# Output projection of the 32 halo tokens: the two halves of w_out's columns, one after the other before, in turn and in two partition ranges after

**Trace summary.** One profiled execution on the slowest core, in us unless ns is written; L12 is line 12 of the kernel. 1 busy time (PEld: TensorE's weight loads), 2 busy tenths in 40 slices (PEclk: granted clock), 3 DMA queues, 4 the chain that ended last, 5 costly groups with the idle time before them and its releaser, 6 DMA issues.

```text
span 485.6 us, 9636 instructions; the slowest of 8 cores (484.3 to 485.6 us)
## 1 busy us (share of the span) xinstructions
PE 472.0 (97%) x2617; PEld 256.9 (53%) x2650; DVE 330.0 (68%) x492; ACT 193.7 (40%) x416; POOL 188.1 (39%) x350
## 2 busy tenths in 40 slices
PE   8699999999999999999999999999999999999995
PEld 6555555455554444555555565555555444455552
DVE  3365578767866666877676778667677567666765
ACT  4553334354334433553343434334443433333334
POOL 4452234444424533443244335425543343232121
PEclk9999999999999999999999999999999999999999
DMA  7999996490101003016999688312241122101114
GB/s 192 196 164 174 215 191 81 104 257 11 45 1 23 17 8 65 2 33 105 143 135 153 92 133 129 57 56 66 86 67 44 23 65 66 43 3 44 45 45 173
DMA packets 36918, 43.08 MB, mean 89 GB/s; under 512 B 29025, under 2 KB 29153, under 8 KB 35458
## 3 DMA queue, kind: packets, MB, share of 16 engines
q0 software_dynamic: 3744, 17.04, 23.6%
q1 hardware_dynamic: 33122, 25.43, 21.3%
HBM read 44.23 MB, written 8.39 MB: 108 GB/s over the span
## 4 chain that ended last, share of the span: by engine, by line
PE 93%; DMA 4%; issue 1%; DVE 1%; ACT 0%; DVEq 0%; POOL 0%; SPq 0%; ACTq 0%; POOLq 0%
PE bank L559 68%; PE bank L624 23%; DMA win<-w_in 3%; PE bank L605 1%; DMA x_sb<-x_in 1%; PE bank L575 0%; DVE x_sb L830 0%; ACT c L664 0%; DVE og L817 0%; ACT squares L692 0%; DVE c L753 0%; POOL win L851 0%; DVEq L477 0%; DVE y L807 0%; DVE ch L742 0%
## 5 line engine op out<-in xcount | busy, mean ns | idle before, releaser
L559 PE MATMUL bank<-xs,win 128*128 128x384 bf16 (+5 forms) x1912 | 350.4, 338 | 3.3 <-DMA win<-w_in 2.9
L559 PEld LDWEIGHTS bank<-xs,win 128*128 128x128 bf16 x1920 | 187.5, 98 | 154.2 <-issue 5.2
L624 PE MATMUL bank<-wout,y 128*128 128x512 bf16 (+1 forms) x503 | 118.2, 379 | 1.3
L921 POOL TENSOR_TENSOR y<-c,sz 128x384 bf16<-128x384 f32 (+2 forms) x40 | 43.1, 1077 | 160.1 <-DVE c L760 143.1
L817 DVE TENSOR_TENSOR og<-bank,gpost 128x512 f32<-128x512 f32 (+1 forms) x66 | 45.3, 689 | 54.4 <-ACT squares L692 54.1
L624 PEld LDWEIGHTS bank<-wout,y 128*128 128x128 bf16 (+1 forms) x528 | 51.6, 98 | 57.9 <-issue 0.3
L692 ACT ACTIVATE squares<-bank 128x512 bf16<-128x512 f32 (+1 forms) x66 | 39.2, 594 | 90.5 <-PE bank L624 90.3
L664 ACT ACTIVATE c<-ch,par_sb 128x384 f32<-128x384 f32 (+2 forms) x40 | 29.2, 730 | 112.5 <-DVE ch L742 112.4
L753 DVE SCALAR_TENSOR_TENSOR c<-ch,par_sb,c 128x384 f32<-128x384 f32 (+2 forms) x80 | 51.6, 645 | 21.2 <-ACT c L664 16.4
L729 DVE SCALAR_TENSOR_TENSOR xt<-x_sb,pre,gpre 128x1024 bf16<-128x1024 f32 x32 | 40.9, 1281 | 10.9 <-POOL pre L874 8.9
L685 ACT ACTIVATE sz<-bank 128x384 f32<-128x384 f32 (+2 forms) x80 | 39.5, 502 | 14.9 <-PE bank L559 14.4
(11 more groups left out here) (49 smaller groups left out, 213.4 us busy)
## 6 DMA issues: line engine op xcount, KB each, us to landing
x_sb<-x_in SPq DMA_DIRECT2D x16, 512.0 KB, 10.2
o<-x_sb SPq DMA_DIRECT2D x15, 512.0 KB, 2.8
win<-w_in POOLq DMA_DIRECT2D x7, 1024.0 KB, 14.6
wout<-w_out POOLq DMA_DIRECT2D x4, 1024.0 KB, 27.9
win<-w_in POOLq DMA_DIRECT2D x7, 512.0 KB, 8.5
win<-w_in POOLq DMA_DIRECT2D x6, 256.0 KB, 14.3
gpost<-gains SPq DMA_DIRECT2D x2, 512.0 KB, 18.2
gpre<-gains SPq DMA_DIRECT2D x1, 512.0 KB, 5.3
```

Source lines behind the costliest of these rows:

```text
L559: mm = e.matmul(b[:, f:w], lhsT=win_sb[j][:, q, k, :], rhs=xs_of(l, i)[:, k, f:w], start=(k == 0), stop=(k == KC - 1))
L624: mm = e.matmul(bank[0:rows, :], lhsT=y_of(l, i)[:, k, at:at + rows], rhs=wout_sb[:, h, k, :], start=(k == order[0]), stop=(k == order[-1]))
L921: e.tensor_tensor(out=y_of(l, i)[:, b, fo:w], in0=c_sb[n % 2][:, fo:w], in1=sz_sb[z % 3][:, fo:w], op=ALU.mult).then_inc(ya_done, 1)
```

**Old kernel.**

| | us |
|---|---|
| Time of 3 runs, median (lowest to highest) | 486.53 (486.31 to 486.81) |
| The profiled execution, its time | 487.11 |
| Its span, slowest core (6) | 485.6 |
| Spans of the 8 cores | 484.3 to 485.6 |
| TensorE busy | 472.0 |
| VectorE busy | 330.0 |
| ScalarE busy | 193.7 |
| GpSimd busy | 188.1 |

**Reference program.**

```python
for l in range(DEPTH):                      # DEPTH = 2
    hn = rmsnorm(x, pre_norm[l])
    proj = jnp.einsum('bsd,dc->bsc', hn, w_in[l])        # 1024 -> 3072
    # b_a, c_a, h_a, z_a, u_b, z_b: 512 columns of proj each
    y_a = b_a * causal_depthwise_conv3(c_a * h_a, conv_w[l], conv_b[l])
    y_a = y_a * jax.nn.silu(z_a)
    y_b = multiscale_pool(u_b, w_pool[l], pool_scale[l]) * jax.nn.silu(z_b)
    y = jnp.concatenate([y_a, y_b], axis=-1)
    out = jnp.einsum('bsc,cd->bsd', y, w_out[l])         # 1024 -> 1024
    x = x + rmsnorm(out, post_norm[l])
```

**Patch.** The halo part of layer 0 gets a function of its own, `halo_results`. It waits for everything first: both y halves in full, both halves of w_out, both banks. Then it runs over k and, inside, over the halves h, so that the groups of half 0 and half 1 advance together. Half 0's result goes into partitions 0 to 31 of its bank, half 1's into partitions 32 to 63 of the next. Stage OM with odd b does nothing on TensorE for this part. ScalarE's and VectorE's reads of half 1 start at partition 32, and the gain is read there too (it is the same in all partitions of gpost); they write to partitions 0 to 31 as before. All other parts are untouched.

```diff
+        def halo_rows(h):
+            return slice(HALO * h, HALO * h + HALO)
+        def rows_of(s):
+            _, rows, slot = PARTS[s[3]][s[2] // 2]
+            return halo_rows(s[2] % 2) if slot is None else slice(0, rows)
...
+                def halo_results(l, p, i):
+                    at, rows, _ = PARTS[i][p]
+                    both = [("OM", l, 2 * p + h, i) for h in range(2)]
+                    late = blocks_of(l, i)[-1]
+                    e.wait_ge(ya_done, nA[("AC", l, late, i)])
+                    e.wait_ge(yb_done, nB[("BU", l, late, i)])
+                    for h in range(2):
+                        e.wait_ge(d_wout[h], 16 * (l + 1))
+                        free_bank(both[h])
+                    for k in range(KC):
+                        for h in range(2):
+                            mm = e.matmul(bank_of(both[h])[halo_rows(h), :], lhsT=y_of(l, i)[:, k, at:at + rows],
+                                          rhs=wout_sb[:, h, k, :], start=(k == 0), stop=(k == KC - 1))
+                            if k == KC - 1:
+                                mm.then_inc(group_done, 1)
...
+                    elif kind == "OM" and PARTS[i][b // 2][2] is None:
+                        if b % 2 == 0:
+                            halo_results(l, b // 2, i)
...
-                        e.activation(out=squares_sb[0:rows, HALF * (b % 2):HALF * (b % 2) + HALF], in_=bank_of(s)[0:rows, :], func=AF.Square,
+                        e.activation(out=squares_sb[0:rows, HALF * (b % 2):HALF * (b % 2) + HALF], in_=bank_of(s)[rows_of(s), :], func=AF.Square,
...
-                        e.tensor_tensor(out=og_sb[n % 2][0:rows, HALF * h:HALF * h + HALF], in0=bank_of(s)[0:rows, :],
-                                        in1=gpost_sb[0:rows, HALF * h:HALF * h + HALF],
+                        e.tensor_tensor(out=og_sb[n % 2][0:rows, HALF * h:HALF * h + HALF], in0=bank_of(s)[rows_of(s), :],
+                                        in1=gpost_sb[rows_of(s), HALF * h:HALF * h + HALF],
```

**Forecast.** TensorE was taken to bound the kernel, busy 472.0 of 485.6 us. Saving 3.45 - 1.73 - 0.04 = 1.68 us, waits and readers at 0: 486.53 - 1.68 = 484.85 us, 8-in-10 range 484.5 to 486.7.

**Effect.** The kernel needs nearly the same time, 0.31% less.

| | before | with the change |
|---|---|---|
| Median of the first comparison, all 7 runs of each | 486.69 us | 485.42 us |
| Lowest | 486.31 us | 484.44 us |
| Ratio | | 0.9969 (0.9956 to 0.9982) |
| Timed again beside another kernel, median | 486.72 us | 485.06 us |
| Ratio there | | 0.9967 (0.9956 to 0.9978) |

The forecast was 484.85 us, 0.35% down. One slow execution of the kernel before (565.5 us) and two of the changed one (581.89 and 581.28 us, with one die at a lower granted clock) count in the medians and not in the ratios; without them the medians of the first comparison are 486.61 and 485.22 us, and the changed kernel's second one is 484.90 us.

What follows compares the result with a forecast made beforehand.

Steps and rivals of the forecast that it cites:

- TensorE's stream is the span: Whole kernel: TensorE busy 472.0 of 485.6 us, so a nanosecond off its stream is one off the span.
- A pair takes the time of one: Halo matmuls: two on separate 32-column strips take 0.216 us together, so eight pairs take 1.73 us, not 3.45.
- The stagger: Halo pairs: the second matmul starts one issue step, 0.04 us, behind the first; counted once, saving 1.68 us.
- The weight load shows (second rival): Halo pairs: each exposes a 98 ns weight load, 0.314 us a pair, 0.94 us saved, 485.6; chance 0.08.
- No overlap: Halo matmuls: the strips take turns, 16 x 0.216 as before; time 486.5; chance 0.16.
- a switch at each change of strip: Halo matmuls: the pipe empties 15 times more, 15 x 0.10 = 1.5 us with no overlap, 488.0; chance 0.09.
- The tile switch at the edges: Halo group's edges: changing tile shape costs 0.10 us going in and 0.11 coming out; both stay.
- The gathered waits cost nothing: Ahead of the first halo matmul: latest input ready at 85.27, 1.4 us ahead of 86.70; cost 0.
- the prediction's case of a chip that reaches this place 1.4 us sooner: First halo matmul: if TensorE got there 1.4 us sooner, the wait for its inputs would show.
- ScalarE's second square at about 89.9: Behind the halo group: half 1 completes at 88.6, so its square can start about 89.9 instead of 90.77.
- what is late next: Tile 2's start: transposed input lands at 94.7, its reader moves from 96.48 to 94.80; cover 0.1 us.
- The sum on the profiled execution: Whole kernel: the profiled 487.11 us less the 1.68 us saving becomes 485.4.

Runs made afterwards that it cites:

- Experiment 2: The changed kernel with both halves written to partitions 0 to 31, still in turn k by k; halo stretch 3.56 us, as before the change.
- experiment 1: The changed kernel with its two loops exchanged, all eight k of half 0, then all of half 1; halo stretch 2.71 us on all cores.
- experiment 8: The changed kernel with the halves in turn in blocks of four k; halo stretch 1.85 us, time 484.48 us.
- experiment 4: The changed kernel with each half's 512 columns cut in two, four strips of 256; halo stretch 0.99 us, median 484.26 us, ratio to before 0.9956.
- experiment 3: The kernel before, its 16 halo matmuls given 128 tokens as stationary operand instead of 32; halo stretch 3.45 us in place of 3.56.
- experiment 7: The changed kernel with the x loads of tiles 3 and 4 issued one block of tile 0 earlier; 485.30 us.

**Why the prediction held, and where it didn't.**

- **TensorE's stream is the span.** Right. 1.72 us off the stream at 86 us came out as 1.7 us at the end of core 3, and 1.5 and 1.6 us in the two ratios.
- **A pair takes the time of one.** Right, at the lower end of its bounds: eight pairs at 0.216. Experiment 2 shows that the strip does it; 1 and 8 show that strict alternation is enough and not needed.
- **The stagger, 0.04 us, taken from the transposes.** Mis-sized by ten: the two starts of a pair are 3 ns apart (85.953 and 85.956 us in the single records), so the saving was 1.72 us and not 1.68. The figure of some 4 ns that the Trainium skill gives ("TensorE: Matmul & The Clock Gate", Part 3) was the better one. Four strips at the full clock agree too: 84.235, 84.238, 84.241, 84.245 us on core 4 of experiment 4.
- **The weight load shows (second rival).** It does not. Sixteen loads of up to 97 ns lie inside 1.84 us. The sentence in Part 3 of the Trainium skill's "TensorE: Matmul & The Clock Gate", that a load overlaps matmuls in flight only for another row group, does not hold here as it reads: both strips use all 128 rows.
- **No overlap, and a switch at each change of strip.** Both fell with the 1.84 us. The tile switch at the edges, 0.10 and 0.11 us, was read rightly, as experiment 3 takes both away. Between the two strips there is none, with 3 ns from one start to the next. With the Trainium skill ("TensorEngine Tiling (Array Packing)", Key Properties) that a change of mode drains the array and a change of tile does not, the runs now agree in both halves.
- **The gathered waits cost nothing.** Right: the first halo matmul begins 0.256 us behind its neighbour, as before. y's last piece came 1.43 us ahead of it on every core, whether the core got there at 83.8 or at 86.7 us. So y moves with TensorE, and the prediction's case of a chip that reaches this place 1.4 us sooner and then waits doesn't arise.
- **ScalarE's second square at about 89.9.** It starts 3.30 us behind the first halo matmul, 90.0 on the clock of before. Right.
- **The step that failed: what is late next.** The prediction took the landing of the transposed input as tied to VectorE and DMA alone, 8.0 us behind the halo group's start, and so left it 0.1 us of cover. That its issue doesn't move is right; that its landing doesn't is wrong. It came 5.5 to 5.9 us behind on seven cores and 7.6 on the eighth, and by the times above that is because the instruction fetch beside it now falls ahead of it. The cover was also measured to the wrong point: TensorE needs 0.34 to 0.44 us from the landing to the first matmul, so the limit is 7.6 us and not 8.07. Seven cores had 1.7 us of cover or more, the eighth next to none, and a landing at 8.0 us would have cost some 0.3 us. That nothing of the gain was lost here is luck: one error, a landing expected too late, covered the other, a limit set too late. The danger itself is real, as experiment 7 shows with its wait of 1.13 us.
- **The sum on the profiled execution.** Forecast 485.4, measured 484.44. The difference is the start of the kernel, as one execution's slowest core reached the halo group 0.75 us sooner than the other's, and 0.2 us in the last output's tail. A sum against a single execution can't be held to better than that.

**What to carry to other kernels.**

Where a matmul has 32 result rows, its 512 moving columns cost as much as for 128 rows (0.216 us either way); give independent results of that kind their own partitions (0, 32, 64, 96) and they stream together, two in the time of one or four in the time of one, with one tile switch of 0.1 us going in and one coming out. Split the columns over all four strips before being content with two: it took a group from 3.56 to 0.99 us here, where the readers had time for the extra pieces. Before shortening TensorE's stream, list the events behind it that hang on another engine or a DMA, how late they may come, and how long the engine needs from the event to its start. With a busier DMA, a landing 9.5 us behind the halo group's start cost 0.05 us before, and one at 8.9 us cost 1.3 us with the change.

**What the runs showed that was not expected.**

- Matmuls for a free strip overtake up to three that wait for a busy one, and did not overtake four: ninth ahead of sixth to eighth in experiment 1, and 1.85 us instead of 2.9 in experiment 8.
- Four strips stream 256 columns each in 0.109 us, at a granted clock of 1.00, from starts 3 to 5 ns apart.
- A fetch of instructions, one packet of 8 KB, holds back the completion of a DMA transpose beside which it falls: 4.0 to 5.2 us from issue to landing before, 2.7 to 3.1 us on seven cores with the change, where it falls ahead of the data. The times coincide to within 4 ns on 32 cores; no run moved the fetch alone.
